# Reordered opening and valley, smaller steps and spread routes in a two-layer attention and expert kernel

## The edit

- Opening: the context tokens are loaded first, the latent ones later. The arguments of the eight decay factors of pass 0 are computed on VectorE during the projection, and ScalarE takes their exponential in one instruction, in buffers that the gathers use later.
- The rows A2, sh2 and g2 are built between the output units instead of after them, and the first tile of a pass is normalised (`norm2`) inside the output projection.
- A projection unit and an output unit take two steps each, with a `yield` between the halves of the contraction; output units come in another order.
- In the valley the keys are projected ahead of the values, into a bank of their own.
- The first route of a window runs after two of the sub-key selections instead of four. Later routes are cut into five parts that stand behind the last five dots of a group instead of all behind the last one.

```diff
         def c_proj(j):
             u0, u1 = U_OF[j]
-            return [7.2] * (u1 - u0) + [0.5] * 2
+            return [3.3, 3.9] * (u1 - u0) + [0.5] * 2
...
+            pool.wait_ge(rt_m, HEADS0)
             for T0, T1_ in WINDOWS:
...
# TensorE, proj
-                        for half in range(2):
+                        for part in range(2 if j == 4 else 0):
+                            for half in range(2):
+                                w = w_wait(pe, ("in", j, g, half)).rearrange("p (k n) -> p k n", n=512)
+                                for k in range(4):
+                                    mm = nc.tensor.matmul(PS[:, ((0, 1, 4)[u % 3], 5)[part], 0:256],
+                                                          HT[:, 4 * half + k, P:2 * P], w[:, k, 256 * part:256 * part + 256],
+                                                          start=half + k == 0, stop=half + k == 4)
+                                if part == 1:
+                                    mm.then_inc((pr_half, pr_mm)[half], 1)
+                            if part == 0:
+                                mm.then_inc(pr_key, 1)
+                        for half in range(2 if j != 4 else 0):
...
                             mm.then_inc((pr_half, pr_mm)[half], 1)
+                            if half == 0:
+                                yield
# TensorE, outp
-                for u in range(2 * nt):
-                    b, t = u // nt, tl[u % nt]
+                for u, (b, e) in enumerate(OUT[p]):
+                    t = tl[e]
...
                         mm.then_inc((op_half, op_mm)[half], 1)
+                        if half == 0:
+                            yield
+                    for which in ROWS_IN_OUT[p][u:u + 1]:
+                        row(p, which)
                     yield
# ScalarE, proj
+                    if u == HEADS0 + 2:
+                        act.wait_ge(rt_arg, HEADS0)
+                        nc.scalar.activation(DC0, DC0, ACT.Exp).then_inc(rt_exp, HEADS0)
# VectorE, proj
+                    if u < u1 and j != 4:
+                        yield
+                    if u < HEADS0:
+                        decay_arg(0, u)
# VectorE, outp
-                for u in range(2 * nt):
-                    b, t = u // nt, tl[u % nt]
+                for u, (b, e) in enumerate(OUT[p]):
+                    t = tl[e]
+                    yield
+                    if u == 3:
+                        norm2(p, 0)
...
                     v.wait_ge(op_x, 2 * t0 + u + 1)
-                    yield
+                    for which in ROWS_IN_OUT[p][u:u + 1]:
+                        row({"g2": G2[:, :], "A2": A2[p], "sh2": SH2}[which], p, which)
+                    yield
# VectorE, ahead of a window
+            def ready_and_route(p):
+
+                steps = prep(p)
+                for _ in range(READY[p] - 2):
+                    next(steps)
+                route(8 * T_OF[p])
+                next(steps)
+                next(steps)
+                route(8 * T_OF[p] + 1)
+                return steps
# VectorE, gathers
-                    if j == TOPK - 1:
-                        if g + 2 < 8 * T1_:
-                            route(g + 2)
+                    if g + 2 < 8 * T1_:
+                        if j == TOPK - 5:
+                            parts = route_in_parts(g + 2)
+                        if j >= TOPK - 5:
+                            next(parts)
# ScalarE, opening
-            act.dma_start(X[:, 0:2, :], a["x"].rearrange("b (t p) d -> p (b t) d", p=P)).then_inc(ld_x, 16)
-            act.dma_start(X[:, 2:4, :], a["ctx"].rearrange("b (t p) d -> p (b t) d", p=P)).then_inc(ld_x, 16)
+            act.dma_start(X[:, 2:4, :], a["ctx"].rearrange("b (t p) d -> p (b t) d", p=P)).then_inc(ld_c, 16)
...
+            act.dma_start(X[:, 0:2, :], a["x"].rearrange("b (t p) d -> p (b t) d", p=P)).then_inc(ld_x, 16)
```

More of the change, by code:

```diff
@@ L149, in backbone @@
         RET = [0, HEADS0, 3 * HEADS0]
-        RMS = {k: n for n, k in enumerate([("n1", 0), ("n2", 0), ("n1", 1), ("n2", 1), ("n1", 2), ("n1", 3),
-                                           ("n1", 4), ("n2", 2), ("n2", 3)])}
+        RMS = {k: n for n, k in enumerate([("n1", 0), ("n2", 0), ("n2", 1), ("n1", 1), ("n2", 2), ("n2", 3), ("n1", 2),
+                                           ("n1", 3), ("n1", 4), ("n2", 4), ("n2", 5)])}
         ROW = {k: n for n, k in enumerate([(p, w) for p in range(4) for w in ("g1", "A2", "sh2", "g2")
@@ L218, in backbone @@
         DT = view(M0 + 3072, 1024, "p (w n) -> p w n", w=2)
+        DC0 = UB[:, 0:4, :].rearrange("p b (h n) -> p (b h) n", h=2)
         OC = view(M0, 1024, "p (t n) -> p t n", t=2)
@@ L236, in backbone @@
         QTB = view(M0, 512, "p (b n) -> p b n", b=2)
-        ld_tab, ld_x, ld_row, ld_g = sem("ld_tab"), sem("ld_x"), sem("ld_row"), sem("ld_g")
+        rest_s = view(M0 + 512, 2 * P, "p (e n) -> p e n", e=2)
+        ld_tab, ld_c, ld_x, ld_row, ld_g = sem("ld_tab"), sem("ld_c"), sem("ld_x"), sem("ld_row"), sem("ld_g")
         setup_t, setup_sc, sc_zero, dv = sem("setup_t"), sem("setup_sc"), sem("sc_zero"), sem("dve_chain")
@@ L304, in backbone @@
         place = {b[0]: n for n, b in enumerate(blocks)}
+        OUT = [[(0, 1), (0, 0), (1, 0), (1, 1)] if len(tl) == 2 else [(0, 0), (1, 0)] for _, tl in PASS]
+        ROWS_IN_OUT = [["A2", "sh2", "g2"], ["A2", "sh2"], [], ["A2", "sh2"]]
         def w_wait(eng, key):
@@ L331, in c_out @@
             nt = len(PASS[p][1])
-            return [1.8] + [0.5] * (2 * nt) + [6.8] * (2 * nt)
+            return [1.8] + [0.5] * (2 * nt) + [3.3, 4.7] * (2 * nt)
         def c_prep(p):
             nt = len(PASS[p][1])
-            return [1.8] * 3 + [2.5] + [0.5] * (4 * nt) + [1.95 * nt] * 16 + [0.5]
+            return [2.5] + [0.5] * (4 * nt) + [1.95 * nt] * 16 + [0.5]
         def table_of(*parts):
@@ L350, in backbone @@
         WINDOWS = [(0, 4), (4, 6)]
-        READY = [3 + 1 + 4 * len(tl) + 5 for _, tl in PASS]
+        READY = [1 + 4 * len(tl) + 5 for _, tl in PASS]
         BESIDE = {0: table_of((c_prep(0)[READY[0]:], 1, 19), (c1, 19, 14 * TOPK + 8),
@@ L702, in prep @@
                 nt, t0 = len(tl), T_OF[p]
-                for which in ("A2", "sh2", "g2"):
-                    if p in (0, 1, 3) and (p, which) in ROW and (p, which) != (1, "g2"):
-                        row(p, which)
-                    yield
                 yield
@@ L809, in norm1 @@
                 root("n1", j, tl)
+                if j == 1:
+                    act.wait_ge(ld_x, 16)
                 act.wait_ge(n_rs, RMS["n1", j] + 1)
@@ L826, in proj @@
                         wd = 256 if UNITS[u][3] == "kv" else 512
-                        act.wait_ge(pr_mm, u + 1)
+                        if j == 4:
+                            act.wait_ge(pr_key, 1)
+                        else:
+                            act.wait_ge(pr_mm, u + 1)
                         if n >= 2:
@@ L911, in ret @@
                     if h < HEADS0:
[L912 to L917, removed]
+                        if p == 1:
+                            act.wait_ge(rt_arg, HEADS0 * p + h + 1)
                             if h >= 1:
@@ L927, in ret @@
                 if p == 1:
+                    act.wait_ge(rt_pv, 2 * HEADS0)
                     act.wait_ge(rt_exp, 2 * HEADS0)
@@ L945, in outp @@
                     yield
+                    if u == 3:
+                        root("n2", t0, tl[0:1])
+                    yield
             def prep(p):
@@ L949, in prep @@
                 nt, t0 = len(tl), T_OF[p]
-                for _ in range(3):
-                    yield
-                root("n2", p, tl)
+                root("n2", t0 + nt - 1, tl[-1:])
                 yield
@@ L1021, in _ @@
             nc.scalar.activation(LG[:, 0, :], LG[:, 3, :], ACT.Exp).then_inc(lg_e, 1)
-            act.wait_ge(ld_x, 32)
+            act.dma_start(X[:, 0:2, :], a["x"].rearrange("b (t p) d -> p (b t) d", p=P)).then_inc(ld_x, 16)
+            act.wait_ge(ld_c, 16)
             for _ in chain(ada(0, range(4)), norm1(0), proj(0), beside(chain(attn(0), ret(0)), ada(0, range(4, 12))), outp(0)):
@@ L1083, in norm1 @@
                 nt = len(tl)
+                if j == 1:
+                    v.wait_ge(ld_x, 16)
                 rms("n1", j, tl, lambda t: XN[:, t % 2, :])
@@ L1098, in norm1, with decay_arg @@
                     yield
+            def decay_arg(p, h):
+                dist = TB[:, T_DIST:T_DIST + 2 * TOK]
+                n = HEADS0 * p + h
+                arg = DC0[:, h, :] if p == 0 else DT[:, 0, :]
+                if p == 1:
+                    v.wait_ge(rt_exp, n)
+                elif h >= 1:
+                    v.wait_ge(rt_arg, h)
+                nc.vector.tensor_scalar(arg, dist, 0.0, LG[:, 0, h:h + 1], ALU.max, ALU.mult)
+                link(nc.vector.tensor_scalar(DT[:, 1, :], dist, 0.0, LG[:, 1, 8 + h:9 + h], ALU.min, ALU.mult))
```

(56 more changed lines are left out.)

2 lines of the change are left out of this document (1 added, 1 removed).

## What the kernel has to compute

```python
for l in range(DEPTH):                       # DEPTH = 2
    hx, hc = modulate(x_lat, norm1_g[l], ...), modulate(x_ctx, norm1_g[l], ...)
    # l = 0: neighbourhood attention and retention; l = 1: windowed attention
    yx, yc = mixer(hx, hc, ...)
    x_lat = x_lat + g1 * yx
    x_lat = x_lat + g2 * peer(modulate(x_lat, norm2_g[l], sh2, sc2), ...)
    if need_ctx:                             # layer 0 only, the same for x_ctx
        ...

def peer(h, w_q, sub_keys, u, v):            # 8 heads, 2 x 128 sub keys, 16 experts each
    q = (h @ w_q).reshape(B, T, 8, 2, 128)
    s = einsum('bthpd,hpnd->bthpn', q, sub_keys)
    s1, i1 = top_k(s[..., 0, :], 16); s2, i2 = top_k(s[..., 1, :], 16)
    top_s, pos = top_k(s1[..., :, None] + s2[..., None, :], 16)   # over 16 * 16
    idx, gate = ..., softmax(top_s)
    act = gelu(einsum('td,ted->te', h, u[idx]))                   # 128 rows of u per token
    return einsum('te,ted->td', gate * act, v[idx])               # 128 rows of v per token
```

## The kernel as it stood

| | us |
|---|---|
| time, median of 3 runs (lowest to highest) | 2865.58 (2855.48 to 2870.63) |
| the profiled execution's own time | 2854.31 |
| its span in the profile | 2852.5 |
| TensorE busy, matmuls | 1931.0 (68%) |
| VectorE busy | 1702.6 (60%) |
| GpSimd busy | 1667.7 (58%) |
| ScalarE busy | 384.3 (13%) |

### Profiler output for the unedited kernel

One profiled execution on the slowest core, in us unless ns is written; L12 is line 12 of the kernel. 1 busy time (PEld: TensorE's weight loads), 2 busy tenths in 40 slices (PEclk: granted clock), 3 DMA queues, 4 the chain that ended last, 5 costly groups with the idle time before them and its releaser, 6 DMA issues.

```text
span 2852.5 us, 22889 instructions
## 1 busy us (share of the span) xinstructions
PE 1931.0 (68%) x7330; PEld 820.5 (29%) x7330; DVE 1702.6 (60%) x4220; ACT 384.3 (13%) x791; POOL 1667.7 (58%) x1542
## 2 busy tenths in 40 slices
PE   6997757768777875555556665677667776555556
PEld 2455632223432541111112111223444342111111
DVE  1243687557877786564545656643589676656541
ACT  1120112012220110011011111111112111101000
POOL 0000137667767777776666766762137767777775
PEclk8997979889878997877777776788877987776779
DMA  6472459999889999999999999994498999999998
GB/s 231 148 265 74 152 195 379 405 406 363 332 321 385 397 399 409 403 390 404 404 404 376 401 375 373 380 386 156 159 329 313 377 398 352 399 374 374 384 374 335
DMA packets 315335, 961.15 MB, mean 337 GB/s; under 512 B 27968, under 2 KB 62928, under 8 KB 314832
## 3 DMA queue, kind: packets, MB, share of 16 engines
q0 software_dynamic: 221184, 805.40, 73.6%
q1 hardware_dynamic: 89872, 146.34, 14.5%
q10 hardware_dynamic: 4160, 7.95, 0.8%
HBM read 958.53 MB, written 1.05 MB: 336 GB/s over the span
## 4 chain that ended last, share of the span: by engine, by line
PE 26%; POOL 25%; DMA 25%; DVE 11%; issue 11%; ACT 1%; SPq 0%; ACTq 0%; DVEq 0%; POOLq 0%
DMA v_rows<-in_peer_v,idx_turned 16%; POOL v_rows L419 13%; POOL u_rows L419 13%; PE ps L763 7%; PE ps L531 7%; DMA u_rows<-in_peer_u,idx 6%; PE ps L694 2%; DVE u_rows L1512 2%; PE ps L732 2%; DMA wring<-in_peer_w_q 2%; PE ps L448 1%; PE ps L567 1%; PE ps L585 1%; PE ps L458 1%; PE ps L486 1%
## 5 line engine op out<-in xcount | busy, mean ns | idle before, releaser
L763 PE MATMUL ps<-v_rows,spread_w 128*32 128x512 f32 x3072 | 950.0, 772 | 649.0 <-DMA v_rows<-in_peer_v,idx_turned 645.7
L1512 DVE CUSTOM_DVE_ANT_0 u_rows<-u_rows,h 128x1024 f32<-128x1024 f32 x768 | 929.4, 1223 | 626.5 <-DMA u_rows<-in_peer_u,idx 622.4
L419 POOL DMA_INDIRECT u_rows<-in_peer_u,idx x768 | 838.5, 1092 | 793.2 <-DVE idx L1455 430.9
L419 POOL DMA_INDIRECT v_rows<-in_peer_v,idx_turned x768 | 827.0, 1077 | 376.3 <-issue 201.7
L763 PEld LDWEIGHTS ps<-v_rows,spread_w 128*32 128x32 f32 x3072 | 192.3, 127 | 1272.3 <-issue 1245.3
L531 PE MATMUL ps<-wring,arena 128*128 128x512 f32 x576 | 270.1, 626 | 15.0 <-DVE arena L1095 8.8
L732 PE MATMUL ps<-arena,wring 128*128 128x256 f32 (+1 forms) x1024 | 189.1, 341 | 17.5 <-DMA wring<-in_peer_w_q 14.7
L732 PEld LDWEIGHTS ps<-arena,wring 128*128 128x128 f32 x1024 | 161.7, 200 | 57.9 <-issue 21.8
L531 PEld LDWEIGHTS ps<-wring,arena 128*128 128x128 f32 x576 | 113.2, 201 | 169.4 <-issue 154.9
L448 PE MATMUL ps<-table,arena 128*128 128x128 f32 x432 | 84.7, 328 | 98.2 <-ACT arena L812 29.5
L458 PE MATMUL ps<-wring,silu_c 128*32 128x512 f32 x384 | 104.1, 805 | 11.0 <-DMA wring<-in_mod_w 11.0
(11 more groups left out here) (179 smaller groups left out, 1590.0 us busy)
## 6 DMA issues: line engine op xcount, KB each, us to landing
wring<-in_mod_w SPq DMA_DIRECT2D x48, 1024.0 KB, 11.6
wring<-in_peer_w_q SPq DMA_DIRECT2D x32, 1024.0 KB, 14.1
wring<-in_ab_w_in SPq DMA_DIRECT2D x28, 1024.0 KB, 6.0
wring<-in_swa_w_in SPq DMA_DIRECT2D x14, 1024.0 KB, 11.7
u_rows<-in_peer_u,idx POOLq DMA_INDIRECT x768, 7.6
v_rows<-in_peer_v,idx_turned POOLq DMA_INDIRECT x768, 7.5
wring<-in_ab_w_out SPq DMA_DIRECT2D x8, 1024.0 KB, 8.8
wring<-in_swa_w_out SPq DMA_DIRECT2D x8, 1024.0 KB, 5.3
```

Source lines behind the costliest of these rows:

```text
L419: nc.gpsimd.indirect_dma_start(out=ring[:, n, :], out_offset=None, in_=table, in_offset=bass.IndirectOffsetOnAxis(ap=index, axis=0)).then_ ...
L763: mm = nc.tensor.matmul(PS[32 * q:32 * q + 32, 6 + e, :], spread_w[:, s // PAIR % 2, 32 * c:32 * c + 32], VB[:, x % NV, e * 512:(e + 1) * ...
L1512: nc.vector.tensor_tensor_reduce(UB[:, slot % NU, :], UB[:, slot % NU, :], H2[:, g // 8 % 3, :], 1.0, 0.0, ALU.mult, ALU.add, av_[:, 0, g ...
```

## A guess before measuring

Opening and valley were taken as TensorE and VectorE chains, the two gather windows per tile as mostly waiting for DMA. Gains of 21 + 7 + 12 = 40 us off 2865.6 gave 2826 us, 2798 to 2852 in 8 of 10 cases.

## Timing with the edit

The edit saved 1.9% of the run time.

The changed kernel takes 2815.23 us (median of 10 runs, 2798.32 to 2825.18); the kernel before, run beside it, 2866.68 us (10 runs, 2855.48 to 2878.27). The ratio is 0.9811, with a 95% interval of 0.9785 to 0.9837: 1.9% faster, some 51 us. Measured again beside the experiments it was 2811.9 against 2860.85 us, ratio 0.9831 (0.9804 to 0.9857).

What follows compares the result with a forecast made beforehand.

Steps and rivals of the forecast that it cites:

- the opening: Everything before the first gather, chains on TensorE and VectorE with little transfer: 21 us off in all.
- The pairs of retention products: Retention before the first gather: without the wait for decay factors, pairs of 3.9 us shrink about 1 us each, some 10 us.
- Rows between the output units and the early normalisation: Between output projection's end and the first turn of normalised tokens, 15.6 us of rows and statistics: about 9 us back.
- Context tokens first: Start of the kernel: loading the context tokens ahead of the others brings 2 us.
- the earlier first route: Before the first dot: brings little, since VectorE has the same work ahead of that dot.
- Valley: Stretch between a tile's two gather windows, chains on TensorE and VectorE with little transfer: 7 us off.
- 5 us from the keys: Between the gather windows: half of the 9.69 us key and value product ahead of its statistics is hidden, 5 us.
- 2 us from the route: Between the gather windows: the route gives about 2 us.
- Where the DMA engines are full nothing changes: Gather windows at a DMA share of 1.03, 405 GB/s: smaller steps and spread routes change nothing.
- Smaller steps in the weak stretches of the windows: Gather stretches at 332 and 324 GB/s together lose roughly 100 us against 405 GB/s; smaller steps recover 12 us.
- That the terms add up: Whole kernel: the gains of 21, 7 and 12 us sum to 40 us off 2865.6.

## Looking back

### Why the prediction was right in the outcome, and where its steps were off

The forecast was 2826 us, 40 us off, 2798 to 2852 us; measured were 2815.23 us, 51 us off, ratio 0.9811. The sign and the range held. That it came this near is in part luck: the opening gave 6 us less than its 21, the windows up to dot 224 gave 6 to 10 us more than their 12.

Main cause. The change gains in two parts of about equal size, and neither carries the outcome by itself. With the new opening and valley alone the kernel took 2827.04 us, ratio 0.9879 to the kernel before; with smaller steps and spread routes alone 2825.83 us, 0.9902; with all together 0.9811, and 0.9831 when measured again. By place, in both traces of the changed kernel: 15 us up to the first dot (VectorE's product with the first `u` gather), 6 to 8 us from there to dot 96, 12 to 14 us between dots 96 and 224, where the second pass runs beside the gathers, and 3 to 9 us in the valley.

- *The pairs of retention products were to shrink by 1 us each once the decay factors were computed earlier, 10 us in all.* This step failed: the term came to about 1 us. TensorE reached the first product 4.0 us earlier, 1.5 of which it had from the loads, but a pair still takes 3.9 us. The prediction took the slow records for a result of the wait ahead of them, and they were not: the clock had fallen before it. Up to 198 us the records filled 7.57 of 8 us at a granted clock of 1.00. Then came a wait of 0.57 us for VectorE, and within the score product behind it, at 199 us, the clock fell to 0.50. The wait for the decay factors (0.85 us, ahead of 200.33 us) came only after that, and the pairs ran at 0.50:

```profile
190.00:198.00 8.00, 7.57 (x57) 5.08 (x56) 4.02 (x15) 1.94 (x6) 0.00 (x0) 1.00 1.00 350
198.00:199.00 1.00, 0.86 (x8) 0.71 (x8) 0.09 (x1) 0.00 (x0) 0.00 (x0) 0.98 1.05 408
199.00:199.50 0.50, 0.47 (x4) 0.00 (x0) 0.00 (x0) 0.00 (x0) 0.00 (x0) 0.50 1.06 406
200.00:203.00 3.00, 2.67 (x10) 2.46 (x11) 0.87 (x2) 0.00 (x0) 0.00 (x0) 0.50 0.03 10
203.00:227.00 24.00, 24.00 (x80) 18.48 (x78) 4.15 (x6) 0.00 (x0) 0.00 (x0) 0.50 0.00 0
...
246.00:272.00 26.00, 26.00 (x97) 14.52 (x98) 6.59 (x8) 0.00 (x0) 0.00 (x0) 1.00 0.29 98
```

  These are windows of the kernel after (stretch, length, busy TensorE first, granted clock third from the end): 24 us of records without a gap at half the clock, that is 1.2 GHz; the output projection from 246 us on had the full one. The Trainium skill, "TensorE: Matmul & The Clock Gate", Part 1, says that "the default state is throttled, and activity releases the throttle"; here records that follow one another without a gap did not release it, and the measurement decides. In the kernel before the clock fell in the same place, within the score product and ahead of the wait of 3.32 us from 201 us on:

```profile
200.00:200.50 0.50, 0.50 (x6) 0.46 (x6) 0.49 (x2) 0.00 (x0) 0.00 (x0) 1.00 1.05 410
200.50:201.00 0.50, 0.49 (x4) 0.00 (x0) 0.48 (x1) 0.00 (x0) 0.00 (x0) 0.67 1.06 414
201.00:204.00 3.00, 0.00 (x0) 0.00 (x0) 2.14 (x5) 0.94 (x2) 0.00 (x0) 0.50 0.14 54
```

  So the wait had not lowered the clock, and taking it away did not bring the clock back. At 1.00 four records of the retention products' shape had taken 0.56 us (195.50 us, L604), at 0.50 eight take 1.97. Of the 4.0 us, 1.6 went again: the square root behind retention now loads its table on the chain, 1.28 us at 233.70, where the kernel before had loaded it at 222.97, behind the exponentials that have moved away and 14 us before it was used:

```profile
222.97 1.28 ACT L926 ACT_TABLE_LOAD   x1
...
237.63 0.22 ACT L926 ACTIVATE gn_stats<-gn_stats 128x16 f32<-128x16 f32 x1 [13.37 <-DVE gn_stats L1345]
```

- *Rows between the output units and the early normalisation: 9 us.* Right. With the rows put back behind the units the first dot came at 331.47 instead of 321.95 us, 9.5 us later. The whole time gained little by it: that kernel took 2815.84 us, ratio 0.9843, since from the first dot to dot 224 it was faster by 5 to 9 us, where putting the rows back also moves the steps of the second pass to earlier slots.

- *Context tokens first: 2 us; the earlier first route: little.* Right: the first projection product came 1.5 us earlier. The first gather came 19.7 us earlier while the first dot gained 14.7, of which 2.2 us arose behind the start of the query products. Opening in all: 14.7 us, not 21: 1.5 from the loads, 0.9 from the decay factors, 10.1 from rows and normalisation, 2.2 from the route. Single microseconds here are no more than a trace can tell: in the kernel with steps and routes alone, its opening in the old order, the first dot came 1.0 us earlier too.

- *Valley: 5 us from the keys, 2 us from the route.* 9.4 and 3.1 us in two traces. Keys ahead of values shortened the time from the first product to the turn of the keys from 14.4 to 9.9 and 11.2 us, so this term was nearly right. The route term failed: from the first turn of normalised tokens to the first dot it gained 0.4 and 0.5 us. The rest is the clock that the late attention got, which the prediction did not have: 20.6 us at a granted clock of 0.93 in one execution and 25.6 us at 0.60 in the other, against 24.8 us at 0.64 in the kernel before.

- *Where the DMA engines are full nothing changes.* Right: between dots 256 and 384, at a DMA share of 1.02 to 1.03, the kernel before took 396.4 us, the changed one 398.6 and 396.9.

- *Smaller steps in the weak stretches of the windows: 12 us.* Too small. From the first dot to dot 224 the changed kernel gained 18.0 and 22.0 us, and with smaller steps and spread routes alone 24.4. In the weak stretch between dots 96 and 224 the time goes with the slots at which the second pass's steps stand: three kernels in which they stand alike, retention's statistics after 155 dots, took 384.9 to 387.4 us there with different openings and rows. Three traces with the statistics after 157 dots and the new opening took 396.2 to 399.2 us, two with 159 dots 402.9 and 403.2. Why is open; earlier is not always better, as the kernel before, at 157 dots, took 409.8 us. GpSimd's waits for TensorE to use up a `v` buffer fell from 36.0 to 27.0 us with the change, but they do not account for it: with units in one step again they were 17.7 us and the stretch took 402.9 us; with empty steps in place of the row steps 17.8 and 385.4.

- *That the terms add up* was assumed. In the traces they do not: up to dot 224 the new opening and valley alone gain 8.5 us behind the first dot, smaller steps and spread routes alone 24.4, together 18.0 and 22.0. The cause is in the table of steps. The change takes the row steps out of it while it raises the cost of the output units, and with that the steps of the second pass stand later than smaller steps alone put them. Three empty steps where the row steps had been, and nothing else changed, brought them forward, and the same stretch took 5 to 9 us less (between dots 96 and 224 alone 11 to 13). In the time, 2806.7 us against 2811.9 us, this lies within the intervals.

What stays open: how steps and routes share their part in the time (with either made whole the ratio was 0.9856 and 0.9841, not to be told from 0.9831), and why the stretch between dots 96 and 224 goes with the slots as it does: the kernel with only the new opening and valley gains 6.6 us there although its steps stand later (159 dots instead of 157).

### What to carry to other kernels

Where side work is dealt out in steps beside a transfer-bound stream, and the slots follow from the costs, removing a step or changing a cost moves every other one: compare stretches between the same events (the n-th dot), list the slots of both kernels before adding up gains, and expect a part of one gain to be lost in the alignment of another. When records behind a wait are slow, look at when the granted clock fell: here it was before the wait, and taking the wait away gave back the wait alone. When a function of ScalarE is moved away, look at which function runs next: here its table load, 1.28 us, came onto the chain.

### What was not expected of the hardware

TensorE's granted clock stayed at 0.50 for 24 us in which its records followed one another without a gap (retention, 64 and 256 columns, 203 to 227 us), while it was 1.00 from 246 to 272 us, where output units and rows also followed without a gap. And the clock of one and the same stretch, the late attention in the valley, was 0.93 in one execution of the changed kernel and 0.60 in another, 20.6 us against 25.6. Over all nine traces it took 20.6 to 21.4 us at 0.84 to 0.93 in four, and 24.8 to 25.9 us at 0.60 to 0.64 in five.
